# An expert stage in float32 on one core: the overflow products taken piece by piece, and one row gather moved to the start of the loop body

**Profiler page.** The page is one execution under the profiler, slowest core; times in us unless marked ns, Lnnn a source line. Parts: engine busy times, 40 slices in busy tenths (PEclk is TensorE's granted clock), DMA queues, the critical chain, the costliest instruction groups (busy, mean ns, idle before and its releaser), DMA issues.

```text
span 2478.1 us, 41791 instructions
## 1 busy us (share of the span) xinstructions
PE 2228.6 (90%) x15519; PEld 1808.2 (73%) x15519; DVE 1807.9 (73%) x2070; ACT 1376.8 (56%) x1547; POOL 527.1 (21%) x457
## 2 busy tenths in 40 slices
PE   5689999776997949999999999999999999999993
PEld 4567788665886737777777777777777777778773
DVE  3489999913434376787788788778778778877885
ACT  4362223465653245666666666666666666666665
POOL 1105787481002000211111011021111111102120
PEclk8899999776998969999999999999999999999997
DMA  5001111001002337988888898898898888989997
GB/s 134 17 21 48 46 48 51 22 17 73 1 1 93 118 103 273 329 295 298 324 308 308 303 320 318 283 333 315 282 333 288 308 322 301 316 298 324 317 322 284
DMA packets 253534, 526.47 MB, mean 212 GB/s; under 512 B 32984, under 2 KB 59736, under 8 KB 253116
## 3 DMA queue, kind: packets, MB, share of 16 engines
q1 hardware_dynamic: 240204, 483.27, 54.6%
q0 software_dynamic: 13264, 42.34, 6.6%
HBM read 490.96 MB, written 35.91 MB: 213 GB/s over the span
## 4 chain that ended last, share of the span: by engine, by line
PE 65%; DMA 10%; ACT 7%; DVE 7%; SPq 5%; issue 5%; POOL 2%; ACTq 0%; DVEq 0%; POOLq 0%
PE ps L1703 11%; PE ps L1705 10%; PE ps L1704 10%; DMA e_raw<-in_w_gate_up_dram 9%; PE ps L1402 6%; PE ps L1404 6%; PE ps L1403 6%; PE ps L1710 4%; PE ps L1581 2%; SPq L722 2%; PE ps L1715 1%; DVE e_wlo L2211 1%; PE ps L1572 1%; SPq L724 1%; SPq L723 1%
## 5 line engine op out<-in xcount | busy, mean ns | idle before, releaser
L2211 DVE TENSOR_TENSOR e_wlo<-e_raw,e_whi 128x2048 fp32r<-128x2048 f32 x410 | 927.2, 2285 | 120.7 <-ACT e_whi L1285 118.6
L1285 ACT ACTIVATE e_whi<-e_raw 128x2048 fp32r<-128x2048 f32 x411 | 783.8, 1915 | 368.2 <-PE ps L1705 180.7
L1703 PE MATMUL ps<-e_whi,xh 128*128 128x512 f32 x1088 | 436.6, 401 | 15.0 <-DVE e_wlo L2211 15.0
L1704 PE MATMUL ps<-e_whi,xl 128*128 128x512 f32 x1088 | 425.1, 391 | 0.0
L1705 PE MATMUL ps<-e_wlo,xh 128*128 128x512 f32 x1088 | 424.7, 390 | 0.0
L933 POOL DMA_INDIRECT x_d<-ym,scur x34 | 72.7, 2137 | 924.2 <-ACT ym L1318 903.7
L1703 PEld LDWEIGHTS ps<-e_whi,xh 128*128 128x128 f32 x1088 | 204.5, 188 | 73.5 <-issue 32.5
L1703 PE MATMUL ps<-e_whi,ath 128*128 128x512 f32 x544 | 221.2, 407 | 21.9 <-DVE atl L2239 21.0
L1705 PEld LDWEIGHTS ps<-e_wlo,xh 128*128 128x128 f32 x1088 | 204.7, 188 | 44.3
L1704 PEld LDWEIGHTS ps<-e_whi,xl 128*128 128x128 f32 x1088 | 204.8, 188 | 38.9
L1705 PE MATMUL ps<-e_wlo,ath 128*128 128x512 f32 x544 | 212.6, 391 | 0.0
(11 more groups left out here) (357 smaller groups left out, 3582.6 us busy)
## 6 DMA issues: line engine op xcount, KB each, us to landing
e_raw<-in_w_gate_up_dram SPq DMA_DIRECT2D x275, 1024.0 KB, 6.0
e_raw<-in_w_down_dram SPq DMA_DIRECT2D x136, 1024.0 KB, 7.9
w_raw<-in_w_in_dram SPq DMA_DIRECT2D x20, 512.0 KB, 3.8
xt<-in_x_dram SPq DMA_DIRECT2D x8, 512.0 KB, 3.6
wo_raw<-in_w_out_dram SPq DMA_DIRECT2D x8, 512.0 KB, 6.7
xr<-in_x_dram SPq DMA_DIRECT2D x8, 512.0 KB, 4.3
x_d<-x SPq DMA_DIRECT2D x8, 512.0 KB, 2.6
h_d<-h SPq DMA_DIRECT2D x8, 512.0 KB, 2.8
```

The costliest lines, as they stand in the source:

```text
L1285: nc.scalar.activation(e_whi[:, m % HRING, :], e_raw[:, m % RING, :], ACT.Copy).then_inc(s.e_hi, 1)
L1703: nc.tensor.matmul(dst, a_hi, slot_hi, start=False, stop=False, skip_group_check=True)
L1704: nc.tensor.matmul(dst, a_lo, slot_hi, start=False, stop=False, skip_group_check=True)
L2211: nc.vector.tensor_tensor(e_wlo[:, m % HRING, :], e_raw[:, m % RING, :], e_whi[:, m % HRING, :].bitcast(F32), ALU.subtract).then_inc(s.e_l ...
```

**Starting point.**

- median of 3 runs: 2479.94 us (2479.48 to 2484.23)
- the profiled execution's own time: 2479.94 us
- its span, first to last instruction: 2478.1 us
- busy: PE / DVE / ACT / POOL: 90% / 73% / 56% / 21%
- mean granted TensorE clock: 0.952
- HBM traffic over the span: 213 GB/s

**Computes.**

```
logits = xf @ router_w + router_b;  top 4 of 32 experts for each token, gates = softmax
for each expert e and each of its tokens:
    gu  = x @ w_gu[e] + b_gu[e]                       # (1024, 2048)
    glu = min(gu[:, :1024], 7);  lin = clip(gu[:, 1024:], -7, 7)
    act = glu * sigmoid(1.702 * glu) * (lin + 1)
    y   = act @ w_dn[e] + b_dn[e]                     # (1024, 1024)
x += sum over the 4 experts of gate * y
```

**Patch.** Two edits. TensorE makes the overflow product of each piece at that piece, with half as many matmuls, and no longer waits at an even piece for the odd one. GpSimd's gather for a small unit goes to the top of the loop body of its own repetition, from a place ahead of the scatter of the previous repetition's small unit to a place behind it; the gather ahead of the loop goes away, the counts follow, and so does a wait behind the loop.

```diff
-            gather(Unit(0, 2, 1, "L"), ROW_S, 3)
             with gp.Fori(0, LARGE) as i:
                 large, small = Unit(i, 2, 0, "L"), Unit(i, 2, 1, "S")
+                gather(Unit(i, 2, 1, "L"), i + ROW_S, i * 6 + 3)
                 gather(Unit(i, 2, 2, "S"), i + ROW_L + 1, i * 6 + 4)
                 gather_over(Unit(i, 1, 1, "S"), i + ROW_O + 1, i * 6 + 5)
                 scatter(large, i + ROW_L, i * 6 + 6)
                 scatter_over(large, Unit(i, 1, 0, "L"), i, i * 6 + 7)
-                gather(Unit(i, 2, 3, "L"), i + ROW_S + 1, i * 6 + 8)
                 gp.wait_ge(s.st_yo, Unit(i, 1, 0, "L").nth(16, 32))
-                scatter(small, i + ROW_S, i * 6 + 9)
-            gp.wait_ge(s.ld_xg, 16 * (2 * LARGE + 2))
+                scatter(small, i + ROW_S, i * 6 + 8)
...
             gp.wait_ge(s.ld_xo, 16 * LARGE + 16)
-            gp.wait_ge(s.ld_xg, last.nth(16, 32))
+            gp.wait_ge(s.ld_xg, last.nth(16, 16))
...
                 high(u, p)
-                if u.kind == "L" and half == 0:
+                if u.kind == "L":
                     if p == 0:
                         pe.wait_ge(s.e_xoh, v.nth(1, 1))
                         pe.wait_ge(s.e_yo, v.nth(1, 1))
-                    if j == 1:
-                        pe.wait_ge(s.e_over, v.nth(8, 8 + (2 if g else 1)))
-                    high(u, p + 1)
-                    in_groups(2 + g, P, selo[:], bias.bitcast(F32)[:, D * g + 512 * j:D * g + 512 * j + 512], True, False)
-                    for k in range(KC):
-                        raw = gu_piece(e_raw, (p + k // 4) % RING)
-                        in_groups(2 + g, P, xo[:, k, :], raw[:, k % 4, :], False, k == KC - 1)
+                    if half == 0:
+                        if j == 1:
+                            pe.wait_ge(s.e_over, v.nth(8, 8 + (2 if g else 1)))
+                        in_groups(2 + g, P, selo[:], bias.bitcast(F32)[:, D * g + 512 * j:D * g + 512 * j + 512], True, False)
+                    raw = gu_piece(e_raw, p % RING)
+                    for c in range(4):
+                        in_groups(2 + g, P, xo[:, 4 * half + c, :], raw[:, c, :], False, half == 1 and c == 3)
                 low(u, p)
...
                 high(u, p)
-                if u.kind == "L" and q % 2 == 0:
+                if u.kind == "L":
                     if q == 0:
                         pe.wait_ge(s.e_over, v.nth(8, 8 + 5))
-                    pe.wait_ge(s.e_aoh, v.nth(2, q // 2 + 1))
-                    high(u, p + 1)
-                    if q == 0:
                         in_groups(2, D // GROUPS, selo[:], bias.bitcast(F32)[:, 2 * D:3 * D], True, False)
-                    for c in range(4):
-                        raw = dn_piece(e_raw, (p + c // 2) % RING)
-                        in_groups(2, D // GROUPS, ato[:, 2 * q + c, :], raw[:, c % 2, :], False, 2 * q + c == KC - 1)
+                    if q % 2 == 0:
+                        pe.wait_ge(s.e_aoh, v.nth(2, q // 2 + 1))
+                    raw = dn_piece(e_raw, p % RING)
+                    for c in range(2):
+                        in_groups(2, D // GROUPS, ato[:, 2 * q + c, :], raw[:, c, :], False, 2 * q + c == KC - 1)
...
                     if u.kind == "X" and p == 8:
-                        pe.wait_ge(s.ld_xg, u.nth(16, 48))
+                        pe.wait_ge(s.ld_xg, u.nth(16, 32))
                         x_transposes(2)
```

More of the change, by code:

```diff
@@ L968, in _ @@
                 scatter_over(large, Unit(i, 1, 0, "L"), i, i * 6 + 7)
-                gather(Unit(i, 2, 3, "L"), i + ROW_S + 1, i * 6 + 8)
                 gp.wait_ge(s.st_yo, Unit(i, 1, 0, "L").nth(16, 32))
-                scatter(small, i + ROW_S, i * 6 + 9)
-            gp.wait_ge(s.ld_xg, 16 * (2 * LARGE + 2))
+                scatter(small, i + ROW_S, i * 6 + 8)
             with gp.Fori(0, nl) as j:
-                gather(Unit(j, 1, 2 * LARGE + 1, "X"), j + ROW_X + 1, j * 2 + 6 * LARGE + 4)
-                scatter(Unit(j, 1, 2 * LARGE, "X"), j + ROW_X, j * 2 + 6 * LARGE + 5)
+                gather(Unit(j, 1, 2 * LARGE + 1, "X"), j + ROW_X + 1, j * 2 + 6 * LARGE + 3)
+                scatter(Unit(j, 1, 2 * LARGE, "X"), j + ROW_X, j * 2 + 6 * LARGE + 4)
             last = Unit(nl, 1, 2 * LARGE, "X")
             gp.wait_ge(s.ld_xo, 16 * LARGE + 16)
-            gp.wait_ge(s.ld_xg, last.nth(16, 32))
+            gp.wait_ge(s.ld_xg, last.nth(16, 16))
         @block.scalar
```

**After the run.** Slower: a run takes 1.9% more time than it did.

The changed kernel takes 2528.3 us (median, 2527.8 to 2529.8), the kernel before 2481.9 us in the same series: a ratio of 1.0187, 95% interval 1.0174 to 1.0201, or 46 us slower. The forecast of 2552 us was on the right side, and its range held the time; the loss was forecast at 72 us, half as much again as it is.

What follows compares the result with a forecast made beforehand. The prediction took TensorE to bound the kernel; 22 (block changes) - 15 (piece 5 wait) + 59 (late gather) - 10 (small unit) + 16 (clock) = +72 on 2479.94, giving 2552 us, range 2500 to 2585.

Steps and rivals of the forecast that it cites:

- transposes wait for the late gather: Large unit, behind piece 2: TensorE's transposes stall 3.95 us for gathered rows in 15 repetitions, +59 us.
- six more changes in 16 large units: Overflow blocks go from 6 to 12 a large unit; each extra change in and out costs 0.23 us, +22 us.
- wait at piece 5: Large unit: TensorE's wait for `e_wlo` at piece 5, about 1.05 us each, 14 times, is covered by the stall, -15 us.
- small unit shorter: Small unit: with the gather's 0.5 MB out of its piece loads it wins 0.6 us a repetition, -10 us.
- granted clock: After 7 in 10 of the new stalls, TensorE runs at half speed for 3 us, costing 1.5 us each, +16 us.
- a gather lands 15.1 or 13.6 after the scatter's start: Taken from two X-unit cases; mean 14.3 us puts the landing 16.55 us into the large unit, against transposes due at 12.6.
- Rivals 1 and 2: Gather not queued behind the scatter, 2495 us, chance 0.10; gather hidden altogether, 2481 us, chance 0.06.
- That chain to `e_wlo` of piece 5 doesn't move (ready by 23.3): Large unit: despite late transposes, piece 5's `e_wlo` is ready by 23.3 us, before TensorE reaches it at 26.7.
- Removing the early wait for the odd piece gives 0: TensorE's wait for piece p + 1 at an even piece is not among its listed waits, so dropping it changes nothing.
- So TensorE sets the pace there, and only 2% of its time can be won by removing waits: Expert stage: TensorE is busy 391 of 400 us, transfer engines 88%, no other engine above 81%.

Runs made afterwards that it cites:

- atl_first_reads_split: TensorE's piece-by-piece overflow added to the kernel before with SyncE's reads spread and ScalarE's part of `atl` ahead of piece 12 in small units: 2489.1 us, 1.0022.
- gather_first: The changed kernel with the small gather put ahead of the small scatter, held until the same `ym` is ready: 2510.2 us, 1.0115 of the kernel before.
- gather_only: The kernel before with only the small gather moved behind the small scatter, overflow blocks left whole: 2500.4 us, 1.0078.
- two_buffers: The kernel before with a separate row buffer, index buffer and semaphore for small units, their gather moved into the large unit: 2480.1 us, 0.9995.
- atl_first: The kernel before with ScalarE making its part of `atl` ahead of piece 12 in small units, reads unchanged: 2484.1 us, 1.0003.

**Why the prediction was right, and where it missed.**

The sum against what the runs show, in us over the kernel:

| term | forecast | measured | from |
|---|---|---|---|
| transposes wait for the late gather | +59 | +37 | 36.5 listed, 15 waits |
| six more changes in 16 large units | +22 | +36 | 52.22 less 49.98, 16 times; 37 by the run's time |
| wait at piece 5 | -15 | about -12 | 11.9 listed before, 1.4 after |
| small unit shorter | -10 | -16 | 36.97 against 37.98 |
| granted clock | +16 | about +4 | 0.98 in 2 of 14 repetitions |
| sum | +72 | +49 | measured +46 |

The first row is what the transposes waited, not what the late rows cost by themselves. Half blocks without a stall bring TensorE to piece 5 at 23.1 (`atl_first_reads_split`), the changed kernel starts it at 26.0, and its `e_wlo` is ready at 25.2. So with rows in time 2.1 of those 2.9 us would have been lost to the late weight piece; as an estimate, only the other 0.8 a repetition, 12 us in all, hang on the rows alone.

- *The gather queues behind the scatter and the transposes wait*: right in place, number (15) and cause. The size was off: "a gather lands 15.1 or 13.6 after the scatter's start". It starts 3.75 behind, not 4.25 or 5.46, and lands, where it ended a stall, about 13 after the scatter's start, so the stalls are 1.7 to 2.8 us, not 3.95. The transposes start 15.34 after the unit's first matmul on average, not 16.55; 1.1 of the 1.2 between them is the start. The time from the gather's start to its landing, about 9.3, was as forecast. Rivals 1 and 2, in which the gather is quicker or hidden, are refuted; `gather_first` shows what would have been needed for them.
- *"That chain to `e_wlo` of piece 5 doesn't move (ready by 23.3)"*: this step failed. It is ready at 25.2, for the reasons shown with `gather_only`: the chain over SyncE's reads does not follow the small unit's gain, and the moved gather runs beside the three loads. That the number did not suffer is luck: the stall stood in front of it and covered it, so that it was paid once.
- *Each block costs its change*: right, and mis-sized: the forecast took all 1.86 us of the 64 instructions for the block's own work and found 0.23 beside it, but a part of the price lies inside the 1.86. It is 0.37 in all, so that six more blocks cost 2.2 us, not 1.4. This error made up for part of the first.
- *The wait at piece 5 goes*: it did. *Removing the early wait for the odd piece gives 0*: on this base it did not show, but `two_buffers` and `atl_first` have this wait (7.8 and 9.3 us) once TensorE is faster elsewhere, so it was just hidden.
- *The clock falls in 7 of 10*: wrong. It fell in 2 of 14. The stalls were shorter than I had forecast (up to 2.80), and among stalls of about this length before, one in two was followed by 0.50. Length alone does not explain it, as the two that were followed by a fall are among the middle ones; what does is not shown.
- *"So TensorE sets the pace there, and only 2% of its time can be won by removing waits"*: this is the step that failed in kind. It does for most of the repetition, but not from piece 8 of the small unit to piece 5 of the large one. The small unit's gain (0.6 forecast, 1.0 measured) was counted as won by itself; `two_buffers` and `atl_first` show that by itself it is worth nothing. In the changed kernel the stall is counted from the small unit's end and lasts longer than this chain, so that the gain did count there and the sum still held. `gather_only` shows the same from the other side: I reckoned 0 for it and it cost 20 us.

What stays open: no run has the late rows without the later weight piece, so that the 12 us for them in the changed kernel stay an estimate; and why the clock fell behind two of 14 stalls and not behind the others.

**What to carry to other kernels.**

A transfer moved behind another one of the same queue is late by its own start and by what the one ahead still has to move: take its landing from a place in the trace where the two stand in that order, and its start too. Ask as well what it will then run beside, here three weight loads: a listed wait can hide another one of nearly its length. A block of differently shaped matmuls has a price of its own each time it is entered and left, so it should be made whole. And ahead of a sum of waits won and lost, follow the chain of waits once around the loop: where it leaves the busiest engine, savings inside that stretch are worth nothing until the other branch (here three reads of a queue's engine) is opened, and here both together gave 1.25%.

**What the runs showed of the hardware beyond this.**

- Groups of narrow plain-float32 matmuls among the wide ones cost 0.37 us each time they are entered and left, for 64, 32 and 16 instructions alike (large units of 49.98, 52.22 and 55.12 us with 6, 12 and 20 blocks).
- SyncE's read of a number from memory costs 2.67 us for the first of a repetition's three and 0.98 for the others, plus 0.62 each for the second step of it; the transfer engines moved nothing from 1467.0 to 1471.5, as no load was started.

```profile
1467.00:1471.50 4.50, 4.50 (x24) 3.48 (x26) 4.50 (x5) 1.97 (x2) 0.00 (x0) 1.00 0.00 0
```

- Three 1 MB loads started within 1.4 us with a scatter among them: the last landed 12.0 us after its start. With the reads spread, the longest of the same line from 1440 to 1500 us took 8.3 us:

```profile
DMA to landing us min/median/max: 5.1/7.0/8.3
```
